# A two-block network on one core: order of the state space tile, start of POOL's passes, residual additions between low parts, gate counts

**Profiler page.** The page is one execution under the profiler, slowest core; times in us unless marked ns, Lnnn a source line. Parts: engine busy times, 40 slices in busy tenths (PEclk is TensorE's granted clock), DMA queues, the critical chain, the costliest instruction groups (busy, mean ns, idle before and its releaser), DMA issues.

```text
span 2279.2 us, 27732 instructions
## 1 busy us (share of the span) xinstructions
PE 2239.0 (98%) x11201; PEld 1843.8 (81%) x11201; DVE 1277.6 (56%) x1886; ACT 924.6 (41%) x1689; POOL 167.1 (7%) x149
## 2 busy tenths in 40 slices
PE   8999999999999999999999999999999999999998
PEld 6886888878888888888887788888878788787777
DVE  5999887745833434735474583343462843642664
ACT  3253764343422323345434342232353534533453
POOL 1110000220400000400023040000000000000000
PEclk9999999999999999999999999999999999999999
DMA  6352235323332332321151233333233132122113
GB/s 173 105 156 74 75 123 192 129 93 113 104 126 94 93 109 93 118 78 56 56 194 65 84 95 112 104 98 94 93 112 104 44 93 75 56 93 93 56 38 120
DMA packets 181588, 226.95 MB, mean 100 GB/s; under 512 B 17587, under 2 KB 140214, under 8 KB 180438
## 3 DMA queue, kind: packets, MB, share of 16 engines
q1 hardware_dynamic: 169686, 192.23, 26.8%
q10 hardware_dynamic: 9664, 22.33, 2.7%
q0 software_dynamic: 2112, 10.64, 1.4%
HBM read 213.78 MB, written 9.18 MB: 98 GB/s over the span
## 4 chain that ended last, share of the span: by engine, by line
PE 89%; DVE 6%; ACT 3%; issue 1%; DMA 0%; ACTq 0%; DVEq 0%
PE gemm L668 27%; PE gemm L670 26%; PE gemm L669 26%; PE aux L801 3%; PE aux L1058 1%; PE aux L1080 1%; DVE w_lo L2341 1%; PE aux L1438 1%; PE gemm L977 1%; DVE x_lo L2364 1%; ACT w_hi L1493 1%; DVE work L2479 1%; PE aux L1424 1%; PE aux L1393 1%; DVE mxs L3055 0%
## 5 line engine op out<-in xcount | busy, mean ns | idle before, releaser
L668 PE MATMUL gemm<-x_hi,w_hi 128*128 128x512 f32 x1288 | 515.9, 401 | 4.2 <-DVE x_lo L2364 4.2
L669 PE MATMUL gemm<-x_lo,w_hi 128*128 128x512 f32 x1288 | 503.7, 391 | 0.0
L670 PE MATMUL gemm<-x_hi,w_lo 128*128 128x512 f32 x1288 | 503.6, 391 | 0.0
L2341 DVE TENSOR_TENSOR w_lo<-raw,w_hi 128x1024 fp32r<-128x1024 f32 x222 | 281.4, 1290 | 275.2 <-ACT w_hi L1493 274.3
L1493 ACT ACTIVATE w_hi<-raw 128x1024 fp32r<-128x1024 f32 x222 | 228.1, 1053 | 270.5 <-PE gemm L670 245.3
L668 PE MATMUL gemm<-w_hi,y_hi 128*128 128x512 f32 (+1 forms) x832 | 321.6, 387 | 1.3 <-DVE h L2428 1.3
L669 PE MATMUL gemm<-w_lo,y_hi 128*128 128x512 f32 (+1 forms) x832 | 316.9, 381 | 0.0
L2337 DVE TENSOR_TENSOR w_lo<-raw,w_hi 128x1024 fp32r<-128x1024 f32 x140 | 172.4, 1252 | 247.2 <-ACT w_hi L1491 239.0
L668 PEld LDWEIGHTS gemm<-x_hi,w_hi 128*128 128x128 f32 x1288 | 243.2, 189 | 72.7 <-issue 18.0
L670 PE MATMUL gemm<-w_hi,y_lo 128*128 128x512 f32 x768 | 299.0, 389 | 0.0
L670 PEld LDWEIGHTS gemm<-x_hi,w_lo 128*128 128x128 f32 x1288 | 243.1, 189 | 51.8
(11 more groups left out here) (345 smaller groups left out, 2818.0 us busy)
## 6 DMA issues: line engine op xcount, KB each, us to landing
raw<-in_mlp_w_dram SPq DMA_DIRECT2D x64, 1024.0 KB, 5.3
raw<-in_w_in_dram SPq DMA_DIRECT2D x31, 1024.0 KB, 5.2
raw<-in_odd_w_in_dram SPq DMA_DIRECT2D x12, 1024.0 KB, 5.3
raw<-in_even_w_in_dram SPq DMA_DIRECT2D x10, 1024.0 KB, 5.2
raw<-in_even_w_in_dram SPq DMA_DIRECT2D x16, 512.0 KB, 5.2
raw<-in_xa_w_k_dram SPq DMA_DIRECT2D x8, 1024.0 KB, 5.3
raw<-in_xa_w_v_dram SPq DMA_DIRECT2D x8, 1024.0 KB, 5.4
raw<-in_even_w_out_dram SPq DMA_DIRECT2D x8, 1024.0 KB, 5.0
```

What stands on the lines that cost most here:

```text
L668: pe.matmul(dst, a_hi, b_hi, start=first, stop=False)
L669: pe.matmul(dst, a_hi, b_lo, start=False, stop=False)
L670: return pe.matmul(dst, a_lo, b_hi, start=False, stop=last)
L2341: dve.tensor_tensor(w_lo[:, s % W_SLOTS, :, :], raw[:, s // 2 % RAW_SLOTS, :, half], w_hi[:, s % W_SLOTS, :, :].bitcast(F32), ALU.subtract)\
```

**Old kernel.**

| | before |
|---|---|
| median of 3 runs | 2277.96 us (2277.14 to 2279.14) |
| profiled execution, its own time | 2280.97 us |
| span of the profiled execution | 2279.2 us |
| TensorE busy | 2239.0 us, 98% |
| VectorE busy | 1277.6 us, 56% |
| ScalarE busy | 924.6 us, 41% |
| POOL busy | 167.1 us, 7% |
| TensorE busy, 240 to 330 us (state space part) | 83.09 of 90 us |

**Task.**

```python
# state space part, per tile of 128 tokens (16 heads, state of 128)
y_diag = einsum(cb * decay, x * dt)            # inside the tile
y_off  = einsum(c, previous state, exp(a_cs))  # from the state
state  = state * chunk_decay + einsum(b, decay_to_end, x * dt)
y = rms_norm((y_diag + y_off + x * d_skip) * silu(z))
# around each of six residual steps
h = layer_norm(ALPHA * h + part(h), gain, bias)
# last block
merged = sigmoid(gm0) * ua + sigmoid(gm1) * ub + sigmoid(gm2) * uc
```

**Change tried.** In the state space tile, VectorE updates the state before it adds and gates the tile's output, and the running sums of the convolution go to the tile's end. Each of POOL's five passes waits for an output chunk of a later product. In the output projection of the gated linear attention, two low parts come between the first two residual additions. The counts of gate products made by each attention unit, and held back for the branch's end, are other ones.

```diff
@@ -215,7 +215,8 @@
 
 def gate_steps(b, n, units):
 
-    return KC + (KC * KC - (2 if b == "a" else 1) * KC) * (n + 1) // units
+    first = KC + dict(a=2, b=1, c=0)[b]
+    return first + (KC * KC - first - (KC if b == "a" else 0)) * (n + 1) // units
 
 
 
@@ -609,8 +610,9 @@
                 name = ROW_NORMS[n]
                 pool.wait_ge(gain_loaded, 32 * (n + 1))
                 wait_aux(pool, ("turn", name, KC - 1))
-                if name in ("a0", "a1"):
-                    chunk_read(pool, stage_chunk("mlp" + name[1]) + 2)
+                stage, later = dict(m0=("xq0", 1), a0=("mlp0", 2), f0=("gla_qk", 2), m1=("xq1", 1),
+                                    a1=("mlp1", 2))[name]
+                chunk_read(pool, stage_chunk(stage) + later)
                 for t in range(TT):
                     for half in range(2):
                         cols = slice(512 * half, 512 * half + 512)
@@ -1283,12 +1285,12 @@
                         turns(u, next_aux(name, "T", u, g), g).then_inc(aux_done, 1)
                     if b != "c" and n + 2 < len(us):
                         scores(us[n + 2])
-                    gate_products(b, min(gate_steps(b, n, len(us)), KC * KC - 4))
+                    gate_products(b, min(gate_steps(b, n, len(us)), KC * KC - (8 if n + 1 < len(us) else 6)))
                     for g in range(2 if b == "c" else 1):
                         aux_read(pe, name, "T", u, g)
                     values(u, next_aux(name, "PV", u)).then_inc(aux_done, 1)
                     after(u)
-                gate_products(b, KC * KC - 2)
+                gate_products(b, KC * KC - 3)
 
             def turned_output(name, b, n):
                 pe.wait_ge(S["y_tm_ready"], n + 1)
@@ -2441,13 +2443,15 @@
                 chunk_read(dve, c)
                 return dve.bn_stats(stats[:, t, half, :], h[:, t, 512 * half:512 * half + 512])
 
-            def residual_moments(stage, base=0, scale=None, norms=0, after=lambda t: None, lag=0, held=1):
-
-                rows_split(stage, base, 0)
+            def residual_moments(stage, base=0, scale=None, norms=0, after=lambda t: None, lag=0, held=1, beside=0):
+
+                split_chunks(2 * (FIRST_PANEL[stage] + base) + 7 - beside)
                 if norms:
                     dve.wait_ge(h_full, 8 * norms)
                 for t in range(TT):
                     c = add_rows(stage, base, 0, t, scale)
+                    if t < beside:
+                        split_chunk()
                     moments(c, t, 0)
                 rows_split(stage, base, 1, held)
                 for t in range(TT + lag):
@@ -2687,8 +2691,6 @@
                 dve.tensor_tensor(skip, xs, spread(row16[:, 2, :], SP_), ALU.mult).then_inc(S["skip_ready"], 1)
                 taps((6, 0, 0, 0)[c])
                 split_to(FIRST_PANEL["xk0"] + 2 * c + 1)
-                if c in (1, 2):
-                    accumulate(c + 1)
                 if c + 1 < TT:
                     dve.wait_ge(S["xw_ready"], c + 1)
                 dve.wait_ge(S["skip_ready"], c + 1)
@@ -2704,14 +2706,6 @@
                         free_aux(dve.tensor_tensor(skip[:, 8 * g:8 * g + 8, :],
                                                    bank[:, :].rearrange("p (a b) -> p a b", b=SP_),
                                                    spread(sm[:, 16 + c, 8 * g:8 * g + 8], SP_), ALU.mult), ("yo", c, g))
-                if c:
-                    aux_read(dve, "yo", c, 1)
-                    step(dve.tensor_tensor(XDT, XDT, skip, ALU.add))
-                else:
-                    aux_read(dve, "yd", c, 1)
-                    chunk_read(dve, stage_end_chunk("z") - 1)
-                dve.tensor_tensor(XDT.rearrange("p a b -> p (a b)"), XDT.rearrange("p a b -> p (a b)"), Z[:, c, :],
-                                  ALU.mult).then_inc(S["gated"], 1)
                 if c + 1 < TT:
                     if c:
                         step(dve.tensor_tensor(st8, st8, spread(sm[:, 8 + c, :], SP_), ALU.mult))
@@ -2725,11 +2719,22 @@
                             free_aux(dve.tensor_copy(ST[:, g, :], bank[:, :]), ("st", c, g))
                     aux_read(dve, "st", c, 1)
                     dve.engine_nop().then_inc(S["state_ready"], 1)
+                if c:
+                    aux_read(dve, "yo", c, 1)
+                    step(dve.tensor_tensor(XDT, XDT, skip, ALU.add))
+                else:
+                    aux_read(dve, "yd", c, 1)
+                    chunk_read(dve, stage_end_chunk("z") - 1)
+                dve.tensor_tensor(XDT.rearrange("p a b -> p (a b)"), XDT.rearrange("p a b -> p (a b)"), Z[:, c, :],
+                                  ALU.mult).then_inc(S["gated"], 1)
+                if c + 1 < TT:
                     differences(c + 1)
                     if c < 2:
                         split_chunk()
                     tile_decays(c + 1)
                     split_to(FIRST_PANEL["xk0"] + 2 * c + 2)
+                    if c in (1, 2):
+                        accumulate(c + 1)
                 else:
                     split_to(FIRST_PANEL["xk0"] + 2 * c + 2)
             taps(CONV_STEPS)
@@ -2998,7 +3003,7 @@
                 gated_tile(hd, TT - 2)
             gated_tile(GH - 1, TT - 1)
             head_operand(GH - 1)
-            residual_moments("odd_out", scale=ALPHA, norms=3, **lagging("m1"))
+            residual_moments("odd_out", scale=ALPHA, norms=3, beside=2, **lagging("m1"))
             filled_columns("m1", "xv1b", FIRST_PANEL["xq1"])
             cross_attention(1)
             small_split(8)
```

**After the run.** Change in run time: +0.29%.

The changed kernel takes 2284.93 us (median of 7 runs, 2283.51 to 2287.19) against 2278.13 us before (7 runs, 2277.14 to 2279.39). The ratio is 1.0029, 95% interval 1.0019 to 1.0039: slower by about 6.8 us, where no change was forecast and 2283 us was the upper end.

What follows compares the result with a forecast made beforehand. TensorE, busy 98% of the span, was taken as the bound, with only some 40 us of idle gaps to win. The terms +2.5 - 1.3 - 1.0 = +0.2 us meant no change: 2278.0 us, between 2272 and 2283.

Steps and rivals of the forecast that it cites:

- TensorE's 4.2 us of waits for banks: State space part: TensorE waits 2.6 us for banks VectorE frees late, 1.6 us for state additions; most should go.
- that term: State space part: next tile's operands about 1.3 us later in each of two tiles, TensorE waits there; 2.5 us lost.
- the first tile's gate should not count: State space part: the first tile's gate adds no loss; operands come later in two tiles only.
- the way to a slower kernel: Running sums hold the next products' banks, 1.3 us in two tiles, nothing won elsewhere: 5.1 us, 2283 us; slower: chance 0.20.
- the gate counts only shift work between neighbouring waits: zero: Changed counts of gate products: work only moves between neighbouring waits, so 0 us in the sum.
- 2.3 us forecast: Outside the state space part: 1.3 us won at the residual addition, about 1.0 us at waits for normalised columns.

**Why the prediction was wrong.**

The kernel became 6.8 us slower (2278.13 to 2284.93 us), for two reasons of about the same size. One: with the state updated first, VectorE gates a tile's output 2.5 us later behind the tile's first addition, and ScalarE, which makes half of the next tile's decays, starts from that gate; TensorE then waits for ScalarE and VectorE, and its clock falls to 1.2 GHz at those waits. With the old order of the tile put back in the changed kernel it took 2281.24 us, 3.7 us less. Two: the new cap on gate products leaves the last attention unit but one of the second and of the third branch with no other products between the transposes of its weights and its values. With the old cap alone put back the changed kernel took 2280.97 us, 4.0 us less.

Point by point:

- The prediction saw the mechanism in the state space part rightly: TensorE's 4.2 us of waits for banks would go, the gate would come later, ScalarE idles for the gate and VectorE for ScalarE, so TensorE would wait there instead. The trace shows just that: the waits for banks are gone, and there are 4.2 us of new waits of TensorE for ScalarE, ScalarE's idle time ahead of the squares 4.34 to 5.94 us, VectorE's ahead of the decay pass 1.31 to 3.74 us.
- The size of that term failed. The prediction put 2.5 us on it; it is 3.7 us (old tile order put back in the changed kernel) to 4.8 us (tile order added to the kernel with POOL's waits and the residual additions alone). What it left out is the clock: it priced the waits alone. The new waits come three together, 1.53, 0.32 and 1.59 us within 5 us, and from within the third on TensorE ran 6.8 us and, a tile later, 3.4 us at 1.2 GHz, where the kernel before stayed at 2.4 GHz. The waits in sum grew by little in the part (7.4 to 7.8 us from 240 to 345 us) while TensorE fell back by 4.4 us; the other 4.0 us of that trace are in the main matmuls that ran slowly (10.2 us at half the speed cost at most 5.1 us).
- A small step failed too: "the first tile's gate should not count". TensorE lost 0.6 us there, with two new waits for ScalarE (0.23 and 0.38 us), in the changed kernel and also with the state first alone; with the multiplication alone, which leaves the first tile as it was, it lost nothing there.
- That the gate's delay is the cause was tested by dose. The state's multiplication alone ahead of the gate, half of the delay and in two tiles only, cost 3.0 us by the times (2.0 us by the trace) without a fall of the clock; the whole state ahead of it, with the running sums left in place, cost 6.8 us (5.9 by the trace) with two falls. The running sums, which the prediction feared in their new place as the way to a slower kernel, don't cost there: by the traces they win about 1.5 us (5.9 against 4.4), which the times don't separate from nothing.
- The step that failed worst is "the gate counts only shift work between neighbouring waits: zero". For the first counts it nearly holds: in the first branch the wait of 0.7 us at the start went, the one at its end grew by 0.7 us, the branch's waits are 3.5 us in all against 3.0, and 0.7 us are lost by the trace. For the cap it doesn't. In the second branch the running count of its 64 gate products stands at 56 after the last unit but two, and the cap of 56 gives the last unit but one nothing; its wait for ScalarE's copy is 1.9 us where the longest was 0.7 before. The old cap of 60 left the last unit without products as well, but there ScalarE had nothing else to do ahead of that copy (it sat idle 2.24 us), and TensorE waited 0.7 us; ahead of the copy of the unit before, ScalarE is busy from 1984.75 us on. In the third branch a wait of 0.7 us came in the same way. The clock is 0.83 from 1990 to 2000 us, where it was 1.00. By the traces the second branch lost 2.8 us and the third 1.0 us; with the old cap back they lost 0.2 us together. The prediction took the counts as a shift of work between neighbouring waits and put no price on a unit that would go without.
- The gains were sized about right by the trace: 2.3 us forecast; TensorE won 1.8 us at two row norms and 0.7 us at the odd output, where 1.0 and 1.3 us were forecast, so part of that fit is luck. With those parts alone the kernel took 2276.31 us, 1.5 us less than before, ratio 0.9998 (0.9989 to 1.0007), so the times don't separate it from nothing.

What stays open: what the whole delay of the gate would cost with the clock up. No run had both, and the falls take some waits away with them, as a slower TensorE comes later to the next wait. For the cap too the split between the longer wait and the slow clock isn't shown.

**What to carry to other kernels.**

Before an update is moved ahead of another operation, look who starts from the operation that now comes later: if an engine idles for it (here ScalarE, 4.34 us) and a third one for that engine, every microsecond of delay goes round the loop once a tile, and waits won at the update are paid there. A filler's counts have to be written out unit by unit after a cap or a rounding changes, beside what the other engines do at that unit: the last unit of the second branch went without filling at 0.7 us of waiting, the one ahead of it cost 2.8 us by the trace. And waits can be dearer than their sum, as TensorE's clock can fall at them: here 0.4 us more of waits came with 4.4 us of loss.

**What the runs showed of the hardware.**

The fall of the clock in the state space part came in all four profiled kernels that had the whole state ahead of the gate, and in none of the four that had not (the kernel before, the old order put back, POOL's waits and residual additions alone, the multiplication alone). In each of the four the first fall came during or just behind the third of three waits (1.53 to 1.55, 0.32 and 1.59 to 1.60 us, within 5 us). The kernel with the multiplication alone had 0.65, 0.51, 0.32, 0.27 and 0.38 us in that place, and a tile later a single wait of 2.2 us, and kept 1.00. In the second branch of the last block the clock fell behind one wait of 1.9 us. So the length of the longest wait doesn't tell whether the clock falls.
